# Building the slot table of a mixture of experts: bf16 one-hot products of split numbers, with the first expert's parts and the first gathers moved ahead of the expert table

### What is the reference?

```python
def _hier_moe(h, w_gr, b_gr, w_er, b_er, w_gate, w_up, w_down):
    ...
    g_prob = jax.nn.softmax((t @ w_gr + b_gr).astype(jnp.float32), axis=-1)
    g_p, g_idx = lax.top_k(g_prob, 1)
    e_logits = (t @ w_er + b_er).astype(jnp.float32).reshape(N, MOE_GROUPS, EXPERTS_PER_GROUP)
    sel = jnp.broadcast_to(g_idx[:, :, None], (N, 1, EXPERTS_PER_GROUP))
    e_in_group = jnp.take_along_axis(e_logits, sel, axis=1)[:, 0]
    e_top, e_idx = lax.top_k(e_in_group, MOE_TOP_K)
    e_w = jax.nn.softmax(e_top, axis=-1) * g_p
    expert_id = g_idx * EXPERTS_PER_GROUP + e_idx
    gates = jnp.sum(jax.nn.one_hot(expert_id, N_EXPERTS, dtype=jnp.float32) * e_w[..., None], axis=1)
    for e in range(N_EXPERTS):
        he = jax.nn.silu(t @ w_gate[e]) * (t @ w_up[e])
        out = out + gates[:, e:e + 1] * (he @ w_down[e]).astype(jnp.float32)
```

### What was edited?

- The slots are computed ahead of the expert table on VectorE. `hot_in` and `hot_dv` become bf16 tensors in other regions.
- The row number is split into the column block's number (1 to 16) and the row within the block (1 to 128). Both are exact in bf16; one product over the 16 blocks with 96 columns yields both, and VectorE puts them together as 128 a + b - 129.
- The product of the weights leaves its place before the loop. The weights are split into three bf16 parts (`weigh_slots`), their product has 144 columns and stands on TensorE after the rows of the second tile are turned, and `slot_weights` adds the parts.
- A new semaphore `rows_known` lets GpSimd issue the first two gathers straight from `idx_u`, before `table_done`. `table_done` now comes when the expert table is there.
- ScalarE rounds the first expert's gate and up weights before it waits for the table, from a fixed ring slot; VectorE's rest of them uses the fixed slot too.

```diff
--- before.py
+++ after.py
@@ -196,8 +196,9 @@
         place = reg_lat[:, 4 * D:4 * D + T * E].rearrange("p (t e) -> p t e", e=E)
         picked = reg_lat[:, 4 * D + T * E:4 * D + 3 * T * E].rearrange("p (a t e) -> p a t e", a=TOPK, e=E)
         hot = reg_lat[:, 3 * D:3 * D + TOPK * T * E].rearrange("p (a t e) -> p a t e", a=TOPK, t=T)
-        hot_in = reg_work[:, 2 * D:2 * D + TOPK * T * P].rearrange("p (a t j) -> p a t j", a=TOPK, t=T)
-        hot_dv = reg_work[:, 6 * D + 512:6 * D + 512 + TOPK * T * 2 * TILES_MAX].rearrange("p (a n j) -> p a n j", n=TOPK * T, a=2)
+        hot_in = nc.alloc_sbuf_tensor_at("hot_in", [P, TOPK, T, P], BF16, offset=start_of["reg_lat"])
+        hot_dv = nc.alloc_sbuf_tensor_at("hot_dv", [P, 6, TOPK * T, TILES_MAX], BF16,
+                                         offset=start_of["reg_work"] + 4 * (6 * D + 512))
         over = reg_lat[:, 3 * D + TOPK * T * E:3 * D + 3 * T * E].rearrange("p (e t) -> p e t", t=T)
 
         y_at = [reg_x[:, i * D:(i + 1) * D] for i in range(8)] + [reg_up[:, i * D:(i + 1) * D] for i in range(8)]
@@ -263,6 +264,10 @@
         row_f = sb("row_f", [P, LOOP_TABLE])
         pad = sb("pad", [P, LOOP_TABLE])
         slot_w = sb("slot_w", [P, LOOP_TABLE])
+        row_ab = reg_lat[:, 2 * D + 600:2 * D + 600 + 2 * TILES_MAX].rearrange("p (a n) -> p a n", a=2)
+        w_abc = reg_lat[:, 2 * D + 700:2 * D + 700 + 3 * TILES_MAX].rearrange("p (a n) -> p a n", a=3)
+        w_part = nc.alloc_sbuf_tensor_at("w_part", [P, 3, TOPK * T], BF16, offset=start_of["reg_lat"] + 4 * (2 * D + 856))
+        w_left = reg_lat[:, 2 * D + 880:2 * D + 880 + TOPK * T]
         past = sb("past", [P, LOOP_TABLE])
         slot_in = sb("slot_in", [P, TOPK, T])
         slot_dv = sb("slot_dv", [P, TOPK, T])
@@ -888,19 +894,14 @@
                 ins = mm(PS[:, 1, 0:E], ones_bf[:], member[:, u, :], u == 0, u == T - 1)
             ins.then_inc(rank_done, 1)
 
-            pe.wait_ge(te_in, 1)
-            mm(PS[0:1, 5, 0:P], te_col[:], ident[:], True, True).then_inc(te_turned, 1)
-
-
             for n in range(TOPK * T):
                 if n % 4 == 0:
                     pe.wait_ge(hot_done, n // 4 + 1)
-                ins = mm(PS[:, 2, 0:TILES_MAX], hot_in[:, n // T, n % T, :], hot_dv[:, 0, n, :], n == 0, n == TOPK * T - 1)
+                ins = mm(PS[:, 5, 0:2 * TILES_MAX].rearrange("p (a n) -> p a n", a=2), hot_in[:, n // T, n % T, :],
+                         hot_dv[:, 1:3, n, :], n == 0, n == TOPK * T - 1)
             ins.then_inc(idx_acc, 1)
-            pe.wait_ge(hot_weighed, 1)
-            for n in range(TOPK * T):
-                ins = mm(PS[:, 3, 0:TILES_MAX], hot_in[:, n // T, n % T, :], hot_dv[:, 1, n, :], n == 0, n == TOPK * T - 1)
-            ins.then_inc(w_acc, 1)
+            pe.wait_ge(te_in, 1)
+            mm(PS[0:1, 6, 0:P], te_col[:], ident[:], True, True).then_inc(te_turned, 1)
 
 
 
@@ -950,6 +951,11 @@
             turn_rows(0, 0)
             hidden(0, 0)
             turn_rows(0, 1)
+            pe.wait_ge(hot_weighed, 1)
+            for n in range(TOPK * T):
+                ins = mm(PS[:, 5, 0:3 * TILES_MAX].rearrange("p (a n) -> p a n", a=3), hot_in[:, n // T, n % T, :],
+                         hot_dv[:, 3:6, n, :], n == 0, n == TOPK * T - 1)
+            ins.then_inc(w_acc, 1)
             with pe.Fori(0, rounds) as i:
                 for b in range(2):
                     turn_hidden(i, b)
@@ -1167,6 +1173,11 @@
             nc.scalar.activation(e_exp[:], e_dif[:], ACT.Exp).then_inc(rt_exp, 1)
 
 
+            act.wait_ge(gu_ready, 1)
+            for half in range(2):
+                nc.scalar.activation(wgu_hi[half][:], gu_ring[:, 0:GU].rearrange("p (g k n) -> p g k n", g=2, k=KD)[:, :, half * 4:half * 4 + 4, :],
+                                     ACT.Copy).then_inc(gu_hi, 1)
+
             act.wait_ge(table_done, 1)
             rounds = act.value_load(rounds_i[0:1, 0:1], min_val=E // 2 - 1, max_val=TILES_MAX // 2 - 1)
 
@@ -1193,8 +1204,6 @@
                 act.wait_ge(hid_done, i * 2 + (b + 1))
                 nc.scalar.activation(sil[b], PS[:, 2 + b, 0:FF], ACT.Silu).then_inc(silu_done, 1)
 
-            round_gu(0, 0, 0)
-            round_gu(0, 0, 1)
             rows_out(0, 0)
             round_gu(0, 1, 0)
             silu(0, 0)
@@ -1531,15 +1540,50 @@
             then(dve_.tensor_tensor_scan(tile_end[:], ones[:, 0:E], n_tiles[:], 0.0, ALU.mult, ALU.add))
 
 
+            then(dve_.tensor_tensor(base[:], tile_end[:], n_tiles[:], ALU.subtract))
+            then(dve_.scalar_tensor_tensor(out=place, in0=base[:].unsqueeze(1).broadcast_to([P, T, E]), scalar=float(P),
+                                           in1=PS[:, 0, 0:T * E].rearrange("p (t e) -> p t e", t=T), op0=ALU.mult, op1=ALU.add))
+            for a in range(TOPK):
+                then(dve_.tensor_tensor(picked[:, a], hot[:, a], place, ALU.mult))
+            then(dve_.tensor_reduce(slot[:], picked, AX.X, ALU.add))
+
+
+            then(dve_.tensor_scalar(slot_dv[:], slot[:], 1.0 / P, -0.5 + 0.5 / P, ALU.mult, ALU.add))
+            then(dve_.tensor_scalar(slot_dv[:], slot_dv[:], ROUND, None, ALU.add))
+            then(dve_.tensor_scalar(slot_dv[:], slot_dv[:], -ROUND, None, ALU.add))
+            dve_.scalar_tensor_tensor(out=slot_in[:], in0=slot_dv[:], scalar=-float(P), in1=slot[:], op0=ALU.mult,
+                                      op1=ALU.add).then_inc(place_known, 1)
+            then(dve_.tensor_tensor(hot_dv[:, 0], iota_row[:, 0:TILES_MAX].unsqueeze(1).broadcast_to([P, TOPK * T, TILES_MAX]),
+                                    slot_dv[:].rearrange("p a t -> p (a t)").unsqueeze(2).broadcast_to([P, TOPK * T, TILES_MAX]),
+                                    ALU.is_equal))
+            dve_.tensor_tensor(hot_dv[:, 1], hot_dv[:, 0],
+                               iota_row[:, 1:TOPK * T + 1].unsqueeze(2).broadcast_to([P, TOPK * T, TILES_MAX]), ALU.mult)
+            dve_.tensor_scalar(hot_dv[:, 2], hot_dv[:, 0], row_id[:, 0:1], None, ALU.mult)
+            dve.wait_ge(place_known, 1)
+            for n in range(0, TOPK * T, 4):
+                a, ts = n // T, slice(n % T, n % T + 4)
+                dve_.tensor_tensor(hot_in[:, a, ts, :], iota_row[:].unsqueeze(1).broadcast_to([P, 4, P]),
+                                   slot_in[:, a, ts].unsqueeze(2).broadcast_to([P, 4, P]), ALU.is_equal).then_inc(hot_done, 1)
             then(dve_.tensor_scalar(te_cmp, tile_end[:], row_id[:, 0:1], None, ALU.is_lt))
             then(dve_.tensor_reduce(te_col[:], te_cmp, AX.X, ALU.add))
             dve_.tensor_scalar(te_col[:], te_col[:], float(E - 1), None, ALU.min).then_inc(te_in, 1)
+
+            dve.wait_ge(idx_acc, 1)
+            then(dve_.tensor_copy(row_ab, PS[:, 5, 0:2 * TILES_MAX].rearrange("p (a n) -> p a n", a=2)))
+            then(dve_.scalar_tensor_tensor(out=idx_f[:, 0:TILES_MAX], in0=row_ab[:, 0, :], scalar=float(P), in1=row_ab[:, 1, :],
+                                           op0=ALU.mult, op1=ALU.add))
+            then(dve_.tensor_scalar(pad[:], idx_f[:], 0.0, 4.0 * S, ALU.is_equal, ALU.mult))
+            then(dve_.scalar_tensor_tensor(out=row_f[:], in0=idx_f[:], scalar=-float(P + 1), in1=pad[:], op0=ALU.add, op1=ALU.add))
+            then(dve_.tensor_copy(dst_u[:], row_f[:]))
+            then(dve_.tensor_scalar(past[:], row_f[:], float(S) - 0.5, -float(S), ALU.is_gt, ALU.mult))
+            then(dve_.tensor_tensor(row_f[:], row_f[:], past[:], ALU.add))
+            dve_.tensor_copy(idx_u[:], row_f[:]).then_inc(rows_known, 1)
             then(dve_.tensor_scalar(rounds_f[:, 0:1], tile_end[0:1, E - 1:E], 0.5, 0.25, ALU.mult, ALU.add))
             then(dve_.tensor_scalar(rounds_f[:, 0:1], rounds_f[:, 0:1], ROUND, -ROUND - 1.0, ALU.add, ALU.add))
             then(dve_.tensor_scalar(rounds_f[:, 1:2], rounds_f[:, 0:1], -1.0, None, ALU.add))
             dve_.tensor_copy(rounds_i[:], rounds_f[:])
             dve.wait_ge(te_turned, 1)
-            then(dve_.tensor_scalar(te_f[:, 0, :], PS[0:1, 5, 0:LOOP_TABLE], 1.0, None, ALU.add))
+            then(dve_.tensor_scalar(te_f[:, 0, :], PS[0:1, 6, 0:LOOP_TABLE], 1.0, None, ALU.add))
 
             then(dve_.tensor_scalar(te_f[:, 1, :], te_f[:, 0, :], 1.0 / SLOTS, -2.0 / SLOTS, ALU.mult, ALU.add))
             then(dve_.tensor_scalar(te_f[:, 1, :], te_f[:, 1, :], ROUND, -ROUND, ALU.add, ALU.add))
@@ -1551,44 +1595,28 @@
             dve_.tensor_copy(end_i[:, 1, :], tile_end[0:1, :])
             then(dve_.tensor_copy(te_i[:], te_f[:]))
             dve.sem_inc(tiles_known, 1)
-            then(dve_.tensor_tensor(base[:], tile_end[:], n_tiles[:], ALU.subtract))
-            then(dve_.scalar_tensor_tensor(out=place, in0=base[:].unsqueeze(1).broadcast_to([P, T, E]), scalar=float(P),
-                                           in1=PS[:, 0, 0:T * E].rearrange("p (t e) -> p t e", t=T), op0=ALU.mult, op1=ALU.add))
...
-            dve_.tensor_tensor(hot_dv[:, 1], hot_dv[:, 1],
```

(92 more changed lines are left out.)

### Where does the old version spend its time?

The page is one execution under the profiler, slowest core; times in us unless marked ns, Lnnn a source line. Parts: engine busy times, 40 slices in busy tenths (PEclk is TensorE's granted clock), DMA queues, the critical chain, the costliest instruction groups (busy, mean ns, idle before and its releaser), DMA issues.

```text
span 1180.1 us, 15437 instructions
## 1 busy us (share of the span) xinstructions
PE 1040.5 (88%) x4558; PEld 723.0 (61%) x4559; DVE 734.2 (62%) x978; ACT 445.0 (38%) x709; POOL 340.4 (29%) x307
## 2 busy tenths in 40 slices
PE   0999799999999999994889984799999999999971
PEld 0755576566666666662468874677777777777630
DVE  8288544545455454552559887467777777777548
ACT  0433424443344443341512100355555555555402
POOL 1000304222233232321314331233333333333327
PEclk9999899999999999997989995699999999999986
DMA  9976000111111111114122235378999895698573
GB/s 348 345 254 198 7 12 13 23 19 21 21 27 21 16 25 16 27 15 183 14 74 75 72 125 232 134 286 309 357 343 352 317 343 188 247 343 316 188 293 147
DMA packets 100453, 187.12 MB, mean 159 GB/s; under 512 B 70210, under 2 KB 70210, under 8 KB 85058
## 3 DMA queue, kind: packets, MB, share of 16 engines
q1 hardware_dynamic: 89764, 169.90, 41.6%
q0 software_dynamic: 10656, 16.80, 4.1%
HBM read 181.21 MB, written 27.33 MB: 177 GB/s over the span
## 4 chain that ended last, share of the span: by engine, by line
PE 80%; DVE 12%; DMA 3%; issue 2%; ACT 2%; POOL 0%; DVEq 0%; SPq 0%; ACTq 0%; POOLq 0%
PE banks L606 75%; PE banks L918 3%; DVE kT_lo L1330 2%; DVE reg_mod L1249 2%; DMA reg_work<-reg_work 1%; DMA reg_work<-inv_rows 1%; PE banks L935 1%; DVE reg_h L1349 1%; PE banks L616 1%; PE banks L860 1%; DMA reg_mod<-in_b_mod_dram 1%; DVE reg_x L1669 0%; DVE reg_up L1664 0%; DVE bn L1665 0%; PE banks L648 0%
## 5 line engine op out<-in xcount | busy, mean ns | idle before, releaser
L1610 DVE TENSOR_TENSOR wgu_lo<-gu_ring,wgu_hi 128x2048 fp32r<-128x2048 f32 x72 | 164.6, 2287 | 97.3 <-ACT wgu_hi L1188 95.5
L1188 ACT ACTIVATE wgu_hi<-gu_ring 128x2048 fp32r x72 | 137.7, 1914 | 159.1 <-PE banks L606 134.7
L1057 ACT ACTIVATE reg_work<-banks 128x512 f32<-128x512 f32 x192 | 93.3, 489 | 243.8 <-PE banks L606 243.6
L606 PE MATMUL banks<-reg_work 128*65 128x512 f32 (+1 forms) x448 | 170.4, 479 | 7.5 <-DVE reg_work L1575 7.5
L1338 DVE TENSOR_REDUCE nm<-banks 128x1 fp32r<-128x128 f32 (+7 forms) x128 | 96.6, 755 | 94.7 <-PE banks L606 94.5
L606 PE MATMUL banks<-reg_x,reg_work 128*128 x288 | 129.7, 593 | 1.7 <-DVE reg_work L1621 1.7
L606 PE MATMUL banks<-qT_hi,kT_hi 97*128 97x512 f32 x192 | 121.9, 635 | 1.7 <-DVE reg_x L1416 1.7
L606 PE MATMUL banks<-wgu_hi,xgT_hi 128*128 128x512 f32 x288 | 117.8, 409 | 4.4 <-DVE xgT_lo L1600 4.4
L606 PE MATMUL banks<-wgu_hi,xgT_lo 128*128 128x512 f32 x288 | 114.6, 398 | 0.0
L606 PE MATMUL banks<-wgu_lo,xgT_hi 128*128 128x512 f32 x288 | 113.8, 395 | 0.0
L606 PE MATMUL banks<-kT_hi,qT_hi 96*128 96x512 f32 (+1 forms) x192 | 61.5, 375 | 28.7 <-DVE nm L1338 14.8
(11 more groups left out here) (301 smaller groups left out, 1997.0 us busy)
## 6 DMA issues: line engine op xcount, KB each, us to landing
gu_ring<-in_w_gate_dram SPq DMA_DIRECT2D x32, 1024.0 KB, 6.5
gu_ring<-in_w_up_dram SPq DMA_DIRECT2D x32, 1024.0 KB, 9.4
reg_x<-in_w_down_dram SPq DMA_DIRECT2D x32, 1024.0 KB, 10.0
reg_up<-in_w_mod_dram SPq DMA_DIRECT2D x16, 1024.0 KB, 7.1
reg_x<-in_x_dram SPq DMA_DIRECT2D x2, 2048.0 KB, 14.2
reg_klo<-in_w_mod_dram SPq DMA_DIRECT2D x4, 1024.0 KB, 5.6
reg_work<-in_w_mod_dram SPq DMA_DIRECT2D x4, 1024.0 KB, 5.1
reg_work<-inv_rows SPq DMA_DIRECT2D x32, 128.0 KB, 3.8
```

The source lines that it names most:

```text
L606: return nc.tensor.matmul(o, a, b, start=start, stop=stop, skip_group_check=True)
L1057: nc.scalar.activation(probs[c % 4][:, 0:w], PS[:, 2 + c % 4, 0:w], ACT.Exp).then_inc(exp_done, 1)
L1188: nc.scalar.activation(wgu_hi[half][:], raw[:, :, half * 4:half * 4 + 4, :], ACT.Copy).then_inc(gu_hi, 1)
L1610: dve_.tensor_tensor(wgu_lo[half][:], raw[:, :, half * 4:half * 4 + 4, :], wgu_hi[half][:].bitcast(F32), ALU.subtract).then_inc(gu_lo, 1)
```

### How fast was the old version?

| quantity | before |
|---|---|
| time, median of 3 runs | 1180.89 us (1180.36 to 1181.65) |
| the profiled execution's own time | 1181.88 us |
| its span in the trace | 1180.1 us |
| PE busy over the span | 1040.5 us (88%) |
| PE busy from 680 to 720 us (out projection, routing) | 29.27 of 40.00 us, granted clock 0.81 |
| PE busy from 720 to 748 us (tables, slots) | 15.99 of 28.00 us, granted clock 0.50 |
| DVE busy from 720 to 748 us | 14.75 us |
| PE busy from 748 to 800 us (first tiles) | 45.84 of 52.00 us, granted clock 0.86 |
| PE busy from 800 to 1140 us (the loop over tiles) | 331.42 of 340.00 us, granted clock 0.98; the DMA engines are 0.79 busy |

### What was expected?

The prediction took a serial chain without overlap before the expert loop, and TensorE within the loop (331 of 340 us busy), as the bounds. A first product 10.5 us sooner gave 1180.9 - 10.5 = 1170.4 us, range 1167 to 1174.

### Faster or slower?

New time over old: 0.9882, so faster.

The kernel after took 1166.41 us (median of 4 runs, 1164.56 to 1172.19), the kernel before 1181.27 us beside it (4 runs, 1180.36 to 1182.24). The ratio is 0.9882, 95% interval 0.9847 to 0.9918: faster by 1.2%, some 15 us. The profiled run of after is the fastest of its four, 1164.56 us; the slowest took 7.6 us more, and no trace shows why.

What follows compares the result with a forecast made beforehand.

Steps and rivals of the forecast that it cites:

- a shorter serial chain: Tile counts to first product of the expert loop, 30.5 us before: first product 10.5 us sooner, passed on nearly whole.
- The danger that was named: First tiles: TensorE, idle longer, stays at its low clock and ring waits give back the rest; 1182 us, slower 0.02.
- Table behind the slots: VectorE, ahead of the row numbers: the expert table leaves the serial chain, 3.2 us.
- Product of the row numbers: TensorE: 16 bf16 passes replace 32 f32 passes, ending about 0.5 us after the last one-hot, 4.9 us sooner.
- the second factor: Row numbers: one more pass to make it costs at most 0.9 us, the recombination 0.5 us.
- Gather: First gather: starts 2 us sooner after the row numbers, without index copies or loop count; rows in SBUF 4.5 us later.
- The two paths: Before the first product: gathered rows turned and split, and VectorE's table, count and rests, both ready near 743.
- the move of the weights' product: Expert loop: about 1 us on TensorE, to hide in the 1.7 us gap before the second tile's hidden product.
- The low clock over the first products: TensorE at the loop's start: may move by 1 to 2 us either way.

### Why was the prediction right about the chain and short in its size?

**What was forecast and came.** The forecast was a shorter serial chain between the tile counts and the first product of the expert loop, 10.5 us, passed on whole by a loop that TensorE fills. The chain went from 30.52 to 19.67 us, 10.85 less, and the loop behind it took 349.5 us in every kernel. This chain is the main cause of the measured 14.9 us. The danger that was named, a TensorE that stays at its low clock through the first tiles, did not come: it was at 2.4 GHz from 2.9 us after the first product on, in the kernel before first after 5.7 us.

**Its parts.** The 10.85 us are 7.3 us of earlier row numbers, 1.8 us of an earlier gather behind them, 0.1 us of the gather itself and 1.7 us behind the turned rows.
- Table behind the slots, forecast 3.2 us: with the order of before and the bf16 product the row numbers came 13.42 us after the counts, with the table behind 10.24, so 3.2.
- Product of the row numbers: forecast to end 0.5 us behind the last one-hot, measured 0.6; with the f32 product put back alone the chain was 23.77 us, so bf16 is worth 4.1 us. The forecast took off up to 1.4 us for the second factor and for putting the numbers together; they cost 0.6.
- Gather: forecast to start 2 us sooner behind the row numbers, measured 1.8; forecast 4.5 us from issue to rows in SBUF, measured 4.4.
- The two paths (gathered rows, rests of the first expert's weights) were forecast level and are, within 0.1 us. So each part put back alone lengthened the chain: the gathers by 12.6 us, ScalarE's roundings by 3.75 us.

**The wait that was overlooked.** The forecast had the kernel before wait for the row numbers and the first gather, and the move of the weights' product only had to hide. In the trace of before the path that ended last is another: VectorE waited until 745.7 for the weights' product, so its rests ended at 752.2, and the first product came 5.64 us after the turning of the rows started, against 3.98 us in the kernel after. By the timelines the move is worth these 1.7 us of the chain. The sum came out nevertheless, because it placed the new first product by adding up the new paths, which no longer hold that wait. No run leaves the product there, so its share is read from the timelines alone.

**The term that was missing.** The low clock over the first products was given "1 to 2 us either way", so nothing in the sum. The two first tiles came out 2.7 us shorter in the profiled run. For 1.6 us of that a run shows the cause, in one trace: the moved product (1.16 us on TensorE) fills the gap ahead of the second tile, and the granted clock stays at 1.00. With the product left out, the second tile ran at 0.66 and took 8.4 us instead of 5.7; in the kernel before it took 7.35 us at 0.77. All six traces with the product there had 5.7. The other 1.1 us are 1.3 us in the first tile less 0.2 us of a longer gap. The first tile's first products ran at 1.2 GHz for a different time in nearly every kernel (7 to 14 of 24 products), so they can't be put down to the change.

**What is left open.** 10.85 + 1.6 = 12.5 us have a cause that the runs or the timelines show, and the medians differ by 14.9. No experiment explains the rest. Some stretches vary between traces though they do the same work: up to the tile counts the eight traces need 720.6 to 723.0 us, the tail 54.3 to 58.5 us. Part of the former is the clock again: the first 18 projection products of attention took 6.69 us in the kernel before, 4.34 in the kernel after. The Trainium skill, TensorE: Matmul & The Clock Gate, section "What's actually happening", says that the number of slow products at a start varies from run to run of one kernel; the eight traces, of kernels that share this code, agree (4.34 to 6.69 us for the same 18 products). So the median, 1166.4 us, lies 0.6 us below the range of 1167 to 1174 that was given, while the interval of the ratio on the time before (1162.8 to 1171.2 us) reaches into it. The range was too narrow downwards, having no term for the clock on the good side.

**How the parts collide.** The early gathers were booked at 2 us: no copies of the index columns, no wait for the loop count. With the gathers put back behind the table and its copies, everything else kept, the chain was 32.25 us, longer than in the kernel before. The early roundings let VectorE's rests start sooner; these hold up GpSimd's copies (1.82 and 2.25 us instead of 0.18 each) and then free the ring slot, whose 3 MB of loads go ahead of the gather, which lands after 9.0 us instead of 4.4. With the gathers late but without the copies the chain was 24.12 us. So 8.1 of the 12.6 us are this collision. With the copies kept, the early roundings cost more than they bring: with table, roundings and gathers all in their old places and only the two products as in the kernel after, the chain was 24.56 us.

### What carries over to other kernels?

Cut a serial chain at its joints and time each. Here the product (4.1 us), the order of two tables (3.2 us), the earlier issue of the gather (1.8 us) and a wait of VectorE for a product that the loop did not yet need (1.7 us) make up the gain. Look first at which path ended last in the kernel before. Two level paths mean that each part counts in full. When a part is moved ahead, ask which loads it frees and which engine it holds up: a small latency-bound gather should be issued before the megabytes that the faster part releases. Small work that must be done anyway is well placed where TensorE would idle between two dense stretches, since it may cost less than the clock that the gap would lose.

### What was new of the hardware?

- A GpSimd copy of one column (128x1) took 0.18 us alone and 1.82 to 2.34 us beside VectorE's rests of 128x2048 with two inputs in SBUF, ending when a rest ended. The issue of an indirect gather there took 1.69 to 2.10 us instead of 0.99 to 1.21.
- A gather of 128 rows of 4 KB was in SBUF 4.4 us after its issue when no other loads ran, 9.0 us behind 3 MB of loads.
- With 0.5 us of work in a stretch of 2.2 us TensorE kept 2.4 GHz in the kernel after; with 0.5 us in 3.0 (before) and 0.7 in 3.2 (without the weights' product) its clock fell to 1.2 GHz there or right behind, and 24 products of 512 columns took 7.4 to 8.4 us instead of 5.7.
- At 1.2 GHz a pass of 128x128 f32 weights and 48 columns took 0.22 us (7.06 us / 32). The four bf16 passes of 96 columns behind the last one-hot took 0.52 us, 0.13 us each.
